# Sample attention: keys in quarters on four column groups, and compression as high and low products one sequence ahead

## The edit

Scores, softmax and values of a sequence are laid out on 128 partitions in place of 32: the keys are split into quarters, and quarter j's scores go to PSUM partitions 32j to 32j + 31, by one matmul each with a 32-column stationary. Selected and window scores share one tile `s` of 128 rows. The values are summed per quarter, and a matmul with `fold` (four identities) adds the quarters. The block mask is spread to 128 partitions by a matmul with `spread`, and the row maximum over quarters is found with two small transposes. The compression's first product takes chunks and weights as high and low parts in fp32r, three products for one: ScalarE writes the high part, VectorE the low one. Both halves of the next sequence's chunks are turned in the current sequence, and the key half is multiplied there as well. The loops over sequences are unrolled, the gather indices are used where they lie, the output buffer is doubled, and a copy of the samples' queries and keys made in the prompt stage (`stash`) frees the space of the prompt's tensors.

```diff
-def sample_stage(k, d, res, ident):
+def sample_stage(k, d, stash, ident):
...
+        def turn(b, c, pieces):
+            pe.wait_ge(xc_loaded, 32 * b + 32)
+            for s2 in pieces:
+                n = 16 * b + 8 * c + s2
+                if n >= 4:
+                    pe.wait_ge(low_copied, n - 3)
+                for h in range(KVH):
+                    for half in range(2):
+                        at = ((c * KVH + h) * CSTR + 2 * s2) * HD
+                        to = ps[:, s2 % 4].rearrange("p (n h) -> p h n", h=KVH)[:, h, half * P:(half + 1) * P]
+                        ins = nc.tensor.transpose(to, xc[:, half, at:at + P], ident)
+                ins.then_inc(turned, 1)
+
+        def hidden(b, c, part, pieces=range(8)):
+            pe.wait_ge(low_copied, 16 * b + 8 * c + 8)
...
+            n = KVH * (CN - part)
+            for s2 in pieces:
+                m = part * 8 + s2
+                ins = None
+                for a, v in ((w1_high, x_high), (w1_high, x_low), (w1_low, x_high)):
+                    ins = nc.tensor.matmul(ps[:, 4 + c, 0:n], a[:, c, m], v[:, c, s2, KVH * part:KVH * part + n],
+                                           start=(m == 0 and a is w1_high and v is x_high),
+                                           stop=(m == 15 and a is w1_low))
...
+        def quarters(bank, lo, keys):
+            for j in range(J):
+                ins = nc.tensor.matmul(ps[j * R:(j + 1) * R, bank, lo:lo + keys(j).shape[1]], qr, keys(j),
+                                       start=True, stop=True)
+            return ins
...
-                nc.tensor.matmul(ps[0:R, 4 + n % 2], qr, wT if n == 8 else kT[:, n * 512:(n + 1) * 512],
-                                 start=True, stop=True).then_inc(scores_ready, 1)
...
+                if g == 5:
+                    pe.wait_ge(cubed, 2 * b + 1)
+                    pe.wait_ge(keys_copied, 9 * b + 4)
+                    quarters(4, 0, lambda j: kT[:, j * 512:(j + 1) * 512]).then_inc(scores_ready, 1)
+            pe.wait_ge(cubed, 2 * b + 2)
+            pe.wait_ge(keys_copied, 9 * b + 8)
+            quarters(5, 0, lambda j: kT[:, (4 + j) * 512:(5 + j) * 512]).then_inc(scores_ready, 1)
+            pe.wait_ge(scores_copied, 2 * b + 1)
+            pe.wait_ge(keys_copied, 9 * b + 9)
+            quarters(4, NNEW, lambda j: wT[:, j * P:(j + 1) * P])
+            quarters(4, 0, lambda j: knew[:, 0])
+            quarters(4, NNEW + P, lambda j: knew[:, 1]).then_inc(scores_ready, 1)
...
+        for b in range(NSEQ):
+            more = b + 1 < NSEQ
+            hidden(b, 1, 0)
+            if b:
+                fold_out(b - 1)
...
+            hidden(b, 1, 1)
+            pe.wait_ge(out_ready, b)
+            keys_values(b, 0)
+            keys_scores(b)
+            keys_values(b, 1)
+
+            pe.wait_ge(ckv_ready, b + 1)
+            pe.wait_ge(scores_copied, 2 * b + 2)
+            nc.tensor.matmul(ps[0:R, 5, 0:SCMP], q, ckT[:, 0:SCMP], start=True, stop=True).then_inc(cmp_scores, 1)
+            if more:
+                turn(b + 1, 0, range(8))
...
+            if more:
+                hidden(b + 1, 0, 0, range(4))
...
+            if more:
+                hidden(b + 1, 0, 0, range(4, 8))
...
+            if more:
+                hidden(b + 1, 0, 1)
+            pe.wait_ge(mask_ready, b + 1)
+            nc.tensor.matmul(ps[:, 6, 0:NBLK - 1], spread, score[:, 0, 0:NBLK - 1], start=True, stop=True
+                             ).then_inc(mask_spread, 1)
+            if more:
+                turn(b + 1, 1, range(4))
+            pe.wait_ge(pm_ready, b + 1)
+            nc.tensor.transpose(ps[0:2, 6, 0:P], pm, ident).then_inc(pm_turned, 1)
+            pe.wait_ge(row_ready, b + 1)
+            nc.tensor.transpose(ps[:, 6, 0:2], row, ident[0:2, 0:2]).then_inc(row_turned, 1)
+            if more:
+                turn(b + 1, 1, range(4, 8))
+                pe.wait_ge(low_copied, 16 * (b + 1) + 16)
...
-        for n in range(NTILE):
-            nc.tensor.matmul(ps[0:R, 5, 0:P], pT[:, n],
-                             xs[:, n // CSTR, n % CSTR * KVW + P:(n % CSTR + 1) * KVW],
-                             start=(n == 0), stop=False)
...
+            for n in range(8):
+                for j in range(J):
+                    at = (4 * j + n % 4) * KVW + P
+                    nc.tensor.matmul(ps[j * R:(j + 1) * R, 7, 0:P], pT[:, n, j * R:(j + 1) * R], xs[:, n // 4, at:at + P],
+                                     start=(n == 0), stop=(n == 7 and j > 0))
...
     def scalar(act):
...
+        def highs(b, c, pieces):
+            if b:
+                act.wait_ge(hid_summed, 2 * b - 1 + c)
+            for s2 in pieces:
+                act.wait_ge(turned, 16 * b + 8 * c + s2 + 1)
+                nc.scalar.activation(x_high[:, c, s2], ps[:, s2 % 4], ACT.Copy).then_inc(high_copied, 1)
...
+            if more:
+                highs(b + 1, 0, range(8))
+                highs(b + 1, 1, range(8))
+            act.wait_ge(nb_ready, b + 1)
...
     def vector(dve):
...
+        def lows(b, c, pieces):
+            for s2 in pieces:
+                dve.wait_ge(high_copied, 16 * b + 8 * c + s2 + 1)
+                nc.vector.tensor_tensor(x_low[:, c, s2], ps[:, s2 % 4], x_high[:, c, s2].bitcast(F32), ALU.subtract
+                                        ).then_inc(low_copied, 1)
...
+            nc.vector.tensor_copy(nb, ps[:, 6, 0:2]).then_inc(nb_ready, 1)
+            if more:
+                lows(b + 1, 1, range(8))
```

More of the change, by code:

```diff
@@ L103, in __init__ @@
                     self.projected[name] = places.enter_context(nc.sbuf_tensor(name, [P, words], dtype))
+        self.compressed = {}
+        for n, tensors in enumerate(((("c_x_high", 16 * 512, F32R), ("c_x_low", 16 * 512, F32R),
+                                      ("c_w1_high", 32 * P, F32R), ("c_w1_low", 32 * P, F32R)),
+                                     (("below_w1", 32 * 512 + 32 * P, F32), ("c_w1_raw", 32 * P, F32)))):
+            with ExitStack() as places:
+                for name, words, dtype in tensors:
+                    self.compressed[name] = places.enter_context(nc.sbuf_tensor(name, [P, words], dtype))
         slots = [(m, u) for m in range(3) for u in range(2)]
@@ L1295, in prompt_stage @@
     k.stage(sync=sync, tensor=tensor, scalar=scalar, vector=vector, gpsimd=gpsimd)
-def sample_stage(k, d, res, ident):
+def sample_stage(k, d, stash, ident):
     nc, ps = k.nc, k.ps
[L1307 to L1320, removed]
+    R, CN, J = KVH * GRP * NNEW, 2 * P, 4
+    SELW, ALLW = 2 * 512 + NNEW, 2 * 512 + P + 2 * NNEW
+    A = k.compressed
+    base = k.low
+    w1_raw, w1_high, w1_low = (shaped(A[n][:, :], (2, 16, P)) for n in ("c_w1_raw", "c_w1_high", "c_w1_low"))
+    x_high, x_low = (shaped(A[n][:, :], (2, 8, KVH * CN)) for n in ("c_x_high", "c_x_low"))
+    kT = k.buf(KVH * CN * 8)
+    k.low = base + COMPRESSED
+    xc, xs, xw = k.buf(2, CHW), k.buf(2, CHW), k.buf(4, KVW)
+    w2, b1, pe_in = k.buf(2, HD), k.buf(2), k.buf(2, 16)
+    b2k, b2v, c0 = k.buf(1), k.buf(P), k.buf(2)
+    x, t, hid = (k.buf(KVH * CN) for _ in range(3))
+    ckT, cv = k.buf(CN), k.buf(2 * P)
+    s, pT, pwT, pnT = k.buf(ALLW), k.buf(8, P), k.buf(P), k.buf(2, P)[0:NNEW]
+    wT, wmask = k.buf(WINDOW), k.buf(P + 2 * NNEW)
+    q, qr, knew = k.buf(R), k.buf(R), k.buf(2, NNEW)
+    vnew, wnew = k.buf(P)[0:NNEW], k.buf(P)[0:NNEW]
@@ L1327, in sample_stage @@
-    o = k.buf(3, P)[0:R]
-    NKEYS = 9
+    fold, spread = k.buf(R), k.buf(P)[0:R]
+    mx, mask, pm, row, nb = k.buf(NBLK), k.buf(NBLK - 1), k.buf(2), k.buf(P)[0:2], k.buf(2)
+    rowmax, out, st = k.buf(R)[0:2], k.buf(2 * P + 3), k.buf(8)[0:R]
+    o = k.buf(2, 3, P)[0:R]
     sem = lambda what: k.sem(f"s_{what}")
-    consts_loaded, chunk_ready = sem("consts_loaded"), sem("chunk_ready")
+    params_loaded, consts_loaded, masks_reset = sem("params_loaded"), sem("consts_loaded"), sem("masks_reset")
@@ L1345, in sync @@
-    def sync(sp):
-        comp.sync_start(sp)
+    small_loaded, dve_step = sem("small_loaded"), sem("step")
+    stored = [sem(f"stored{u}") for u in (0, 1)]
+    c0_summed, c0_ready, w1_ready, w1_split = sem("c0_summed"), sem("c0_ready"), sem("w1_high"), sem("w1_split")
+    turned, high_copied, low_copied = sem("chunks_turned"), sem("chunks_high"), sem("chunks_low")
+    hid_summed, cubed, sig_ready, hid_ready = sem("hid_summed"), sem("cubed"), sem("sigmoid"), sem("hid_ready")
+    kv_summed, ckv_ready, q_ready = sem("kv_summed"), sem("ckv_ready"), sem("q_ready")
@@ L1369, in sync @@
[L1369 to L1375, removed]
+                    sp.dma_start(d["branches"][br, new(b), h * 256:(h + 1) * 256].rearrange("t (g n) -> g t n", g=GRP),
+                                 o[h * 16:(h + 1) * 16, b % 2, br, h * HD:(h + 1) * HD]).then_inc(stored[b % 2], 16)
+        for u in (0, 1):
+            sp.wait_ge(stored[u], 96 * (NSEQ // 2))
@@ L1399, in gpsimd @@
[L1399 to L1410, removed]
@@ L1412, in tensor @@
```

(239 more changed lines are left out.)

311 lines of the change are left out of this document (122 added, 189 removed).

## What the kernel has to compute

```python
def nsa_sample(q, qr, kvc, kvs, kvw, cache_cmp, cache_slc, cache_win, page_table, cmp_params):
    ...
    past_cmp = cache_cmp[page_table].reshape(b_sz, past, 2, NSA_KV_HEADS, HEAD_DIM)
    full_cmp = jnp.concatenate([past_cmp, kvc.astype(past_cmp.dtype)], axis=1)
    o_cmp, p_cmp = cmp_branch(qg, full_cmp, tpos, cmp_params)
    n_sel = -(-total // SEL_BLOCK)
    idx, blk_ok = select_blocks(p_cmp, tpos, n_sel)
    ...
    def item(b):
        ...
        o_s = sel_attend(qrg[b], g, ib, blk_ok[b], tpos)
        o_w, _ = shared_attend(qrg[b], win_rows[b][:, 0], win_rows[b][:, 1], wok)
        return o_s, o_w
    o_slc, o_win = lax.map(item, jnp.arange(b_sz))

def select_blocks(p_cmp, tpos, n_sel):
    imp = jnp.einsum('...kgtn,nj->...ktj', p_cmp, cover_matrix(p_cmp.shape[-1], n_sel))
    ...
    score = jnp.where(valid, jnp.where(forced, BIG, imp), NEG)
    vals, idx = lax.top_k(score, min(N_SEL, n_sel))
    return idx, vals > 0.5 * NEG
```

## The kernel as it stood

| | |
|---|---|
| time, median of 3 runs | 2959.1 us (2955.91 to 2959.12) |
| profiled execution, its own time | 2964.5 us |
| its span | 2962.4 us |
| TensorE (PE) busy | 2459.7 us, 83% |
| VectorE (DVE) busy | 1420.2 us, 48% |
| ScalarE (ACT) busy | 1014.8 us, 34% |
| chain that ended last | PE 73%, DVE 12%, DMA 6%, issue 4%, ACT 2% |

### One profiled run, no edit

The page is one execution under the profiler, slowest core; times in us unless marked ns, Lnnn a source line. Parts: engine busy times, 40 slices in busy tenths (PEclk is TensorE's granted clock), DMA queues, the critical chain, the costliest instruction groups (busy, mean ns, idle before and its releaser), DMA issues.

```text
span 2962.4 us, 34908 instructions
## 1 busy us (share of the span) xinstructions
PE 2459.7 (83%) x12558; PEld 1834.0 (62%) x12558; DVE 1420.2 (48%) x2145; ACT 1014.8 (34%) x1262; POOL 227.6 (8%) x198
## 2 busy tenths in 40 slices
PE   8999999878989699999995097469991799999981
PEld 8999999844444455555553097346451688888870
DVE  4211332045554244444442864313233799999874
ACT  3111111112223033333332411111240687787862
POOL 0000000001122000000000200000002011111102
PEclk9999999879989799999997556579995899999995
DMA  4322333330000413333331101352221999999966
GB/s 157 130 91 82 123 123 125 117 120 8 8 4 8 157 66 122 126 130 124 130 130 66 71 11 44 100 175 87 87 91 46 400 408 415 415 413 413 414 258 269
DMA packets 107994, 463.92 MB, mean 157 GB/s; under 512 B 21248, under 2 KB 51872, under 8 KB 90040
## 3 DMA queue, kind: packets, MB, share of 16 engines
q1 hardware_dynamic: 78200, 321.94, 28.6%
q0 software_dynamic: 12384, 93.34, 7.7%
q10 hardware_dynamic: 17344, 47.75, 4.2%
HBM read 390.76 MB, written 79.90 MB: 159 GB/s over the span
## 4 chain that ended last, share of the span: by engine, by line
PE 73%; DVE 12%; DMA 6%; issue 4%; ACT 2%; SPq 1%; POOL 1%; ACTq 0%; DVEq 0%; POOLq 0%; PEldq 0%
PE ps L244 11%; PE ps L246 11%; PE ps L245 10%; PE ps L749 6%; PE ps L2248 4%; PE ps L2236 4%; PE ps L1824 3%; PE ps L1506 2%; PE ps L1449 2%; PE ps L1095 2%; PE ps L1077 2%; PE ps L1440 1%; DVE arena L1643 1%; DMA arena<-in_rope 1%; PE ps L2580 1%
## 5 line engine op out<-in xcount | busy, mean ns | idle before, releaser
L2712 DVE TENSOR_TENSOR e_low<-e_raw,e_high 128x2048 fp32r<-128x2048 f32 x192 | 430.5, 2283 | 57.2 <-ACT e_high L2650 57.2
L2650 ACT ACTIVATE e_high<-e_raw 128x2048 fp32r<-128x2048 f32 x192 | 356.8, 1911 | 18.9 <-ACT arena L2669 18.9
L749 PE MATMUL ps<-arena 128*128 128x510 f32 (+1 forms) x576 | 235.1, 565 | 9.4 <-DVE arena L779 7.9
L244 PE MATMUL ps<-e_high,e_x_high 128*128 128x512 f32 x512 | 203.6, 398 | 10.1 <-DVE e_low L2712 7.5
L246 PE MATMUL ps<-e_high,e_x_low 128*128 128x512 f32 x512 | 201.0, 393 | 0.0
L245 PE MATMUL ps<-e_low,e_x_high 128*128 128x512 f32 x512 | 200.6, 392 | 0.0
L244 PE MATMUL ps<-h_high,wc_high 128*128 128x352 f32 x576 | 187.2, 325 | 1.3 <-ACTq L602 1.3
L245 PE MATMUL ps<-h_low,wc_high 128*128 128x352 f32 x576 | 185.7, 322 | 0.0
L246 PE MATMUL ps<-h_high,wc_low 128*128 128x352 f32 x576 | 185.4, 322 | 0.0
L749 PEld LDWEIGHTS ps<-arena 128*128 128x128 f32 x576 | 104.8, 195 | 125.9 <-issue 123.3
L244 PE MATMUL ps<-w_high,h_high 128*128 128x256 f32 (+1 forms) x576 | 174.5, 303 | 7.8 <-DVE w_low L428 4.9
(11 more groups left out here) (495 smaller groups left out, 4645.5 us busy)
## 6 DMA issues: line engine op xcount, KB each, us to landing
e_raw<-in_w_gate SPq DMA_DIRECT2D x32, 2048.0 KB, 10.3
e_raw<-in_w_up SPq DMA_DIRECT2D x32, 2048.0 KB, 9.7
e_raw<-in_w_down SPq DMA_DIRECT2D x32, 2048.0 KB, 10.5
scratch_yb<-arena ACTq DMA_DIRECT2D x32, 512.0 KB, 11.1
scratch_zT<-arena ACTq DMA_DIRECT2D x24, 528.0 KB, 2.7
wc_raw<-in_w_cols SPq DMA_DIRECT2D x24, 512.0 KB, 5.4
arena<-in_x_all SPq DMA_DIRECT2D x18, 512.0 KB, 3.6
arena<-scratch_zT SPq DMA_DIRECT2D x8, 1056.0 KB, 7.8
```

What stands on the lines that cost most here:

```text
L244: nc.tensor.matmul(out, ah, bh, start=start, stop=False)
L749: ins = nc.tensor.matmul(out, self.w1[:, c, part * 8 + s2], x, start=(part + s2 == 0), stop=(part + s2 == 8))
L2650: nc.scalar.activation(high[m][:, c], raw[m][u][:, c], ACT.Copy).then_inc(high_ready[m], 1)
L2712: nc.vector.tensor_tensor(low[m][u][:, c], raw[m][u][:, c], high[m][:, c].bitcast(F32), ALU.subtract).then_inc(split_ready[m], 1)
```

## Timing with the edit

The kernel now needs 2.5% less time.

The changed kernel takes 2881.56 us (median of 4 runs, 2868.80 to 2893.29) against 2957.51 us before: 0.9745 of the time, 95% interval 0.9693 to 0.9797. On a second chip, beside the experiments, it took 2876.65 us against 2961.83 us (0.9708, 0.9685 to 0.9732). So about 76 to 85 us are gone. The stage itself shows it: the load that opens the next stage starts at 1546.43 us in place of 1621.55 us.

A forecast was written before the change was run, and what follows sets the result against it. The prediction took the rewritten stage to be bound by TensorE. About 13 us per sequence, 104 us over eight, and some 5 us at the start gave 2959 - 109 = 2850 us, range 2800 to 2900.

The forecast's parts named there:

- 13 us per sequence: Rewritten stage: net gain left after 7 us lost, 104 us over eight sequences.
- Value products: Products after the softmax, 8.81 us before: overlapping column groups, but 64 weight loads, should cut about 5 us per sequence.
- Score products: Nine key groups per sequence: four overlapping column groups cut 8.7 us to 4 us counted, as ScalarE's key copies go on.
- The seam between value products and the next value half: Stretch before the next compression half: shrinks by about 5 us, since that half no longer waits for turned chunks.
- The split of the compression's products: Both compression halves: 96 split products need 22.1 us where two fp32 halves took 27.9 us, 6 us gained.
- Low passes and the longer mask chain: VectorE: sixteen second passes, 0.68 us each, about half meeting softmax and mask chains; with row-maximum turns, 7 us lost.
- Before the first keys: Start of the stage, before the sequences: some 5 us gained once.
- The rival by which the column groups would not overlap: TensorE also waits for low passes and mask chain: 20 us per sequence lost against 11 gained, about 3030 us; slower 0.06.

## Looking back

### Why the prediction was right, and where its sum was not

The change was forecast to save 109 us, 2850 us in all, within 2800 to 2900; it saved 76 us on one chip and 85 us on another, 2881.56 us on the first. The direction and the range were right. The main cause of the gain is the work on four column groups: when only the order of the value products was put back, so that neighbours shared a column group, 45 us of the gain were lost (2921.58 us against 2876.65 us). The sum itself was too large. It promised 13 us per sequence; seven sequences gained 8.0 us each (72.8 to 64.8), and one that was cut into its phases gained 7.0 (72.6 to 65.6). Of these phases the judgements below speak. What the forecast had too large is the compression's part and the seam, and it missed a new wait and a slower clock.

- **Value products, 5 us per sequence expected.** Right: their phase went from 10.5 to 5.3 us. The 45 us lost with the old order are 5.6 us a sequence; about 4.5 of them are the products' own time (7.36 to 8.72 us for 3.19 to 3.64).
- **Score products, 4 us expected**, since ScalarE's copies of the turned keys go on. Right in the trace: keys and scores took 13.6 us before and 9.2 us after. Four products that overlap take 1.07 us where one alone took 0.97. The section "PSUM Bottleneck" of the page "TensorEngine Tiling (Array Packing)" of the Trainium skill warns that once tiling has sped TensorE up, emptying PSUM may set the pace; here score products wait 8.7 us in all for ScalarE's copies, which agrees.
- **The seam between value products and the next value half, 5 us expected.** The forecast saw only a few small products there. In fact TensorE was busy for 4.40 of the seam's 5.20 us, mostly turning chunks, and the change moves these turns into the phase of the mask. And the gather of the next sequence's selected rows used to hide behind seam and value half. It needs the single buffer that the value products have just read, lands 13.5 to 15.4 us after its second issue, and the keys wait for it. From the end of the value products to the next keys it took 19.1 us before and 15.0 after: 4.1 us gained, where the seam (5) and the value half's share of the split (3) were to give 8. The forecast took the end of TensorE's work as the end of the phase and did not look at what that end had been hiding. With keys allowed to start on the first half of the rows the kernel took 2856.53 us, 20 us less than as changed (2876.65 us). The compression rows' gather, issued behind, is not what makes it slow: for the last sequence none follows, and the rows still took 14.37 us.
- **The split of the compression's products, 6 us expected.** This step failed. The products are indeed shorter: at the full clock a value half with the small products around it kept TensorE busy for 12.6 us, where the value half alone had taken 13.9. But with one fp32 product and no low passes the kernel took 2861.97 us, 0.968 of before, no slower than the changed kernel at 0.971. (Both are ratios to runs of before on the same chip.) In the value half the shorter products end in the wait for the gather, 13.3 us over seven sequences with the split and 3.8 without. In the key half and the turns what they save goes into waits for the low passes on VectorE: 27.3 us over seven sequences, where the fp32 kernel waits 8.3 us for ScalarE's copies.
- **Low passes and the longer mask chain, 7 us lost.** Too small. From the compressed softmax to the turned probabilities it was 26.5 us and is 33.3 us, 6.8 us more; but this stretch also holds the key half, which the split was to make 3 us shorter, so that the forecast for it came to 4. The price of a low pass was right (six took 3.60 us). About 1.6 us of the rest are the clock: the first twelve products of the key half took 4.60 us in this sequence, at a mean clock of 0.63, and 3.01 us at 1.00 in the one before.
- **The clock was not in the sum.** All prices were taken at full clock. TensorE worked 6.61 of 11.30 us in the mask phase, and then ran the value products at 0.50, which is 1.2 GHz; the kernel before worked 16.36 of 18.20 us in the phase that held its mask and its key half and kept 1.00 there, and 0.84 in its value products. Products that nothing reads, put into the gaps, brought the clock of a sequence from 0.87 to 1.00, the value products from 3.64 to 1.95 us, and the kernel to 2860.65 us although it did more work, 16 us less by the medians. The section "Why this matters for your kernels" of the page "TensorE: Matmul & The Clock Gate" of the Trainium skill says that idle gaps between bursts throw the clock back, but it speaks of longer gaps: here the longest before the slow value products was 1.9 us. So the trace agrees on the cause and not on the size, and the measurement decides.

Put together, the phases of that sequence give 4.5 us (scores, 0.1 of it those of the compressed keys), 5.2 (value products) and 4.1 (to the next keys) and take 6.8: 7.0 us of the 13. Before the first keys 3.6 us were gained, where 5 were forecast; the last sequence, to the opening of the next stage, gained 15.2.

Whether the last two losses, the wait for the gather and the clock, are independent stays open. With the gaps filled and the keys started on the first half the kernel took 0.964 of the time before (0.959 to 0.969); that holds the keys' early start alone (0.965) as well as the sum of both gains (0.962). In that kernel's trace both gathers (8.4 MB, issued at the end of the value products, landed 22 to 23 us after the last issue) set the pace from the third sequence on. That is read from the chain; an earlier issue of the compression rows' gather, or a second buffer for the selected rows, was not tried. The rival by which the column groups would not overlap, ending near 3030 us, is excluded by the 45 us.

### What to carry to other kernels

When a change takes work away from the engine that sets the pace, look at which transfers start at the end of a phase and ended behind that work: the gather of 14 us, hidden before behind 19 us between value products and keys, became a wait of 0.6 to 3.1 us per sequence as soon as only 12.6 to 14.5 us of work stood before it. Small products over four column groups paid here only when neighbours in program order used different groups. Price a faster product by what waits for its end: here the value half's products ended in a wait for a gather, and the preparation of the split on VectorE stood in the chain.

### What the hardware showed beyond what was expected

The same 64 value instructions took 7.69 us in order of quarters at a mean clock of 0.76, 3.25 us interleaved at 0.59, and 1.95 us interleaved at 1.00: at the full clock four groups overlap so well that one instruction starts about every 30 ns (1.95 us over 64). No wait of TensorE before the slow stretch was long: its longest one in the mask phase was 1.9 us, before the turned probabilities, and the clock of the following products was still at its lower level. And the gather of 4 MB took 14.37 us from its second issue to landing for the last sequence, where nothing competed but a 0.5 MB load.
